# HGRN2 level scores in blocks of 32 by 32 on four column tiles, key steps ahead of the level loop

## The diff under test

`level_blocks` gives the blocks of a level: four diagonal blocks of 32 by 32 for levels -1 to 4, two of 32 by 32 beside the diagonal for level 5, and the one of 64 by 64 as before for level 6. TensorE's matmuls and VectorE's copies follow it: 16 matmuls a level where there were 8, each of half the width on both sides, on four column tiles; and four products or predicated copies of 128 elements a level where there were two of 256. Level 5 takes plain copies. All seven key steps are made ahead of the loop over the levels, where steps 5 to 7 were made inside it, behind levels 1 to 3. Two more areas of `a` are set to zero.

```diff
--- before.py
+++ after.py
@@ -326,6 +326,14 @@
             if m == LEVELS:
                 return sm[:, 16:16 + NC]
             return dt[:, T - (T >> (m - 1)):T - (T >> m)]
+
+        def level_blocks(lv):
+
+            if lv + 1 == LEVELS:
+                return ((0, 64, 64),)
+            if lv + 2 == LEVELS:
+                return ((0, 32, 32), (64, 96, 32))
+            return tuple((32 * j, 32 * j, 32) for j in range(4))
 
         def kdec(m):
 
@@ -1078,14 +1086,13 @@
                                     if lv >= 3:
                                         e.wait_ge(vs["pred"], n * (LEVELS + 1) + (lv - 2))
                                     bank = (lv + 1) % 4
+                                    key = k if lv < 0 else kdec(lv)
                                     for c in range(NC):
-                                        for b in range(1 if lv + 1 == LEVELS else 2):
-                                            s0 = c * CH + 64 * b
-                                            t0_ = s0 + 64 if lv + 1 == LEVELS else s0
-                                            key = k if lv < 0 else kdec(lv)
-                                            query = x1[:, PAD + t0_:PAD + t0_ + 64] if lv < 0 else qd[:, t0_:t0_ + 64]
-                                            last = e.matmul(mx[64 * b:64 * b + 64, bank, 64 * c:64 * c + 64],
-                                                            key[:, s0:s0 + 64], query, start=True, stop=True)
+                                        for row, col, w in level_blocks(lv):
+                                            s0, t0_ = c * CH + row, c * CH + col
+                                            query = x1[:, PAD + t0_:PAD + t0_ + w] if lv < 0 else qd[:, t0_:t0_ + w]
+                                            last = e.matmul(mx[row:row + w, bank, w * c:w * c + w],
+                                                            key[:, s0:s0 + w], query, start=True, stop=True)
                                     last.then_inc(ps["score"], 1)
                             return run
 
@@ -1929,11 +1936,12 @@
                             e.drain()
                             for m in range(1, LEVELS + 1):
                                 tt(fold(m), fold(m - 1)[:, 0::2], fold(m - 1)[:, 1::2], M)
-                                if m <= 4:
-                                    k_step(m)
+                                k_step(m)
                                 e.drain()
 
+                            e.memset(a[32:64, :, 0:32], 0.0)
                             e.memset(a[64:128, :, 0:64], 0.0)
+                            e.memset(a[96:128, :, 64:96], 0.0)
                             if h == FIRST_ML - 1:
                                 gate_copies()
                             e.wait_ge(taken, ht(g, 1))
@@ -1945,20 +1953,16 @@
                                 q_step(lv + 1)
                                 e.drain().then_inc(vs["lev"] if lv + 1 < LEVELS else vs["kw"], 1)
                                 for x in (-1, 0) if lv == 0 else (lv,):
-                                    bank = mx[:, (x + 1) % 4, 0:256].rearrange("p (c t) -> p c t", c=NC)
-                                    for b in range(1 if x + 1 == LEVELS else 2):
-                                        r = slice(64 * b, 64 * b + 64)
+                                    for row, col, w in level_blocks(x):
+                                        r, t = slice(row, row + w), slice(col, col + w)
+                                        bank = mx[r, (x + 1) % 4, 0:w * NC].rearrange("p (c t) -> p c t", c=NC)
                                         if x < 0:
-                                            tt(a[r, :, r], bank[r], bc(ident[r, r], 1, NC), M)
-                                        elif x + 1 == LEVELS:
-                                            e.tensor_copy(a[0:64, :, 64:128], bank[r])
+                                            tt(a[r, :, t], bank, bc(ident[r, t], 1, NC), M)
+                                        elif row != col:
+                                            e.tensor_copy(a[r, :, t], bank)
                                         else:
-                                            mk = lmask[r, 128 * x + 64 * b:128 * x + 64 * b + 64]
-                                            e.copy_predicated(a[r, :, r], bc(mk, 1, NC), bank[r])
+                                            e.copy_predicated(a[r, :, t], bc(lmask[r, 128 * x + col:128 * x + col + w], 1, NC), bank)
                                     e.drain().then_inc(vs["pred"], 1)
-                                if 1 <= lv <= 3:
-                                    k_step(lv + 4)
-                                    e.drain()
                             e.sem_inc(vs["a"], 1)
```

## What the kernel has to compute

```python
def _hgrn2_chunked(q, k, v, log_f, s0):
    def body(s, inp):
        qc, kc, vc, gc = inp
        b = jnp.cumsum(gc, axis=2)
        inter = jnp.einsum('bhtk,bhkv->bhtv', qc * jnp.exp(b), s)
        diff = b[:, :, :, None, :] - b[:, :, None, :, :]
        decay = jnp.exp(jnp.where(mask[:, :, None], diff, -jnp.inf))
        a = jnp.einsum('bhtk,bhsk,bhtsk->bhts', qc, kc, decay)
        intra = jnp.einsum('bhts,bhsv->bhtv', a, vc)
        b_last = b[:, :, -1:, :]
        s_new = (jnp.exp(b_last[:, :, 0, :])[..., None] * s
                 + jnp.einsum('bhsk,bhsv->bhkv', kc * jnp.exp(b_last - b), vc))
        return s_new, inter + intra
...
h = _rmsnorm(x, g_norm) * (1.0 + scale[:, None, :]) + shift[:, None, :]
cols = jnp.split(h @ w_in, np.cumsum(COL_SIZES)[:-1].tolist(), axis=-1)
...
y = x + gate[:, None, :] * (o @ w_out)
```

## The kernel as it stood

| what | before |
|---|---|
| time, median of 3 runs | 2356.12 us (2355.96 to 2357.06) |
| the profiled execution: time, span | 2354.29 us, 2352.5 us |
| TensorE matmul busy | 2297.6 us (98%) |
| VectorE busy | 1288.3 us (55%) |
| GpSimd busy | 937.3 us (40%) |
| level scores, L1087, records | 960, 222 to 228 ns each |
| copy half of a key step, L1914 | 48, 287 ns each |
| TensorE's mean granted clock | 0.993 of full |

### Its profile

The page is one execution under the profiler, slowest core; times in us unless marked ns, Lnnn a source line. Parts: engine busy times, 40 slices in busy tenths (PEclk is TensorE's granted clock), DMA queues, the critical chain, the costliest instruction groups (busy, mean ns, idle before and its releaser), DMA issues.

```text
span 2352.5 us, 50350 instructions
## 1 busy us (share of the span) xinstructions
PE 2297.6 (98%) x21251; PEld 2173.9 (92%) x21251; DVE 1288.3 (55%) x2499; ACT 753.7 (32%) x1219; POOL 937.3 (40%) x668
## 2 busy tenths in 40 slices
PE   5899999999999999999999999999999999999998
PEld 3699999999999999998888999999999999999998
DVE  5465666677776333442127566567667744345444
ACT  2243332333333333421114333233333333334111
POOL 2143343444333444454333333333333344346552
PEclk8999999999999999999999999999999999999999
DMA  9972333555554433368886233355553434433443
GB/s 365 356 228 75 92 92 110 155 155 155 155 155 125 112 104 108 104 196 253 248 285 212 74 92 92 92 156 155 158 160 106 120 98 108 116 95 110 109 119 107
DMA packets 473482, 347.22 MB, mean 148 GB/s; under 512 B 18701, under 2 KB 417513, under 8 KB 471937
## 3 DMA queue, kind: packets, MB, share of 16 engines
q1 hardware_dynamic: 473258, 344.02, 49.9%
HBM read 312.07 MB, written 32.09 MB: 146 GB/s over the span
## 4 chain that ended last, share of the span: by engine, by line
PE 88%; DVE 5%; DMA 3%; DVEq 2%; ACT 1%; issue 1%; POOL 1%; SPq 0%; ACTq 0%; POOLq 0%
PE pj L722 70%; PE mx L728 3%; DMA rows<-in_w_ada 2%; PE mx L1087 2%; PE mx L1113 2%; DVE t L1596 1%; PE mx L843 1%; PE mx L1101 1%; PE mx L809 1%; PE pj L1218 1%; PE mx L1065 1%; PE mx L1115 1%; PE mx L1105 1%; ACT t L1300 1%; PE mx L990 1%
## 5 line engine op out<-in xcount | busy, mean ns | idle before, releaser
L722 PE MATMUL pj<-hh,whi 128*128 128x260 f32 x4928 | 1419.0, 288 | 8.0 <-DVE hl L1596 7.6
L690 POOL TENSOR_TENSOR wlo<-raw,whi 128x512 fp32r<-128x512 f32 x632 | 891.7, 1441 | 1313.7 <-ACT whi L1300 1313.7
L722 PE MATMUL pj<-hl,whi 128*128 128x260 f32 x4928 | 1392.4, 283 | 0.0
L722 PE MATMUL pj<-hh,wlo 128*128 128x260 f32 x4928 | 1389.8, 282 | 0.0
L722 PEld LDWEIGHTS pj<-hh,whi 128*128 128x128 f32 x4928 | 928.5, 188 | 52.5 <-issue 47.1
L722 PEld LDWEIGHTS pj<-hl,whi 128*128 128x128 f32 x4928 | 928.3, 188 | 0.0
L722 PEld LDWEIGHTS pj<-hh,wlo 128*128 128x128 f32 x4928 | 927.9, 188 | 0.0
L1300 ACT ACTIVATE whi<-raw 128x2048 fp32r<-128x2048 f32 x158 | 302.9, 1919 | 250.6 <-PE pj L722 173.3
L1300 ACT ACTIVATE xv<-pj 128x260 f32<-128x260 f32 x188 | 64.7, 383 | 386.4 <-PE pj L722 386.2
L1596 DVE SCALAR_TENSOR_TENSOR o<-pj,mod,t 128x260 f32<-128x260 f32 (+1 forms) x56 | 24.6, 480 | 231.1 <-PE pj L722 215.5
L1300 ACT ACTIVATE t<-t 128x520 f32<-128x520 f32 (+1 forms) x125 | 78.9, 631 | 175.2 <-DVEq L1850 128.6
(11 more groups left out here) (304 smaller groups left out, 2331.4 us busy)
## 6 DMA issues: line engine op xcount, KB each, us to landing
raw<-in_w_in SPq DMA_DIRECT2D x256, 512.0 KB, 5.4
raw<-in_w_out SPq DMA_DIRECT2D x64, 512.0 KB, 5.6
lev<-in_w_ada SPq DMA_DIRECT2D x90, 256.0 KB, 4.9
rows<-in_w_ada SPq DMA_DIRECT2D x22, 1024.0 KB, 12.7
lev<-in_w_ada SPq DMA_DIRECT2D x39, 512.0 KB, 5.9
out<-ss SPq DMA_DIRECT2D x32, 512.0 KB
xv<-in_w_ada SPq DMA_DIRECT2D x25, 512.0 KB, 5.8
y_kept<-o SPq DMA_DIRECT2D x2, 4160.0 KB, 15.8
```

The costliest lines, as they stand in the source:

```text
L690: last = e.tensor_tensor((wlo_third if t == 2 else wlo[:, par, :])[:, cs], w[:, cs], high_of(t)[:, cs].bitcast(F32), ALU.subtract)
L722: last = e.matmul(pj[:, 2 * par + b, 0:HALF], w[:, par, kb * P:(kb + 1) * P], x[:, kb, b * HALF:(b + 1) * HALF], start=(kb == 0 and m == 0 ...
```

## Expected

TensorE, 98% busy and in order, was taken to set the end; -9 (visits) + 7.5 + 0.7 (late product) + 3 (level 2) = +2 us, +3 with GpSimd's stretching, so 2359 us, range 2347 to 2371.

## Measured

The kernel now needs 0.69% more time.

The changed kernel takes 2371.39 us (2370.30 to 2372.15), the one before 2356.04 us beside it: a ratio of 1.0069 (95% interval 1.0058 to 1.0081), so 15.35 us or 0.7% slower. The profiled span grew from 2352.5 to 2368.2 us. TensorE is busy for 2294.3 us, 3.3 us less than before: the work became cheaper, and waiting took its place.

A forecast was written before the change was run, and what follows sets the result against it.

The forecast's parts named there:

- What bounds the kernel: TensorE sets the end: 98% busy, in order, hardly waiting, so every microsecond saved or waited at HGRN2 level scores shows.
- The saving in the visits: TensorE's level scores: 0.25 to 0.32 us a level, over seven levels and eight heads 7 to 11 us saved, say 9.
- The fall-back to 10 ns a record: TensorE's level scores on four tiles: 10 ns a record, from tiny matmuls that started 24 records in 0.24 us.
- The late query product: Before level 0: 2.2 us of key steps and memsets added, TensorE waits about 1.9 us in four heads, 7.5 us.
- all such stretching in the kernel: GpSimd stretching VectorE's operations moves the sum from +2 to +3 us.
- the fourth head of a layer: First query product there has 1.9 us of slack, so the added work costs 0.7 us for both layers.
- Level 2: Four predicated copies take about 1.3 us instead of 0.91; its query comes some 0.4 us late, 3 us over eight heads.
- The key steps in the loop: Key steps leave levels 1 to 3, but VectorE had slack there; no saving in the sum.

## Review

### Why the prediction was wrong: the queue ahead of the query product met GpSimd

The kernel became 15.35 us slower. The main cause is that three key steps of VectorE now stand ahead of the first query product of a head, which the scores of level 0 read. In four of eight heads they run into GpSimd's subtraction, TensorE waits 3.9 us for the product, and its clock falls to 1.2 GHz behind the wait. With the change whole but that subtraction held back until the product was made, the kernel took 2357.68 us, 1.0015 times the time before (1.0005 to 1.0024), where the whole change took 1.0069 times. With the key steps alone moved and the blocks left as they were it took 2376.03 us, 1.0096 times.

The sum from the trace of the changed kernel: TensorE's visits to the level scores save 0.39 us for levels -1 and 0 and 0.23 us for each of levels 1 to 5, 1.54 us a head, so -12.3 us; waits for the level scores +20.3 us; half clock +7.2 us (17.0 us at 1.2 GHz, less 0.9 us of it in which TensorE stood still, times 1 - 0.120 / 0.216, as projection matmuls start 0.216 us apart there and 0.120 us apart elsewhere). That makes +15.2 us, beside a span longer by 15.7 us.

Lines of the kernel before that two of the steps below go by (the query product of the first head; a subtraction and the query product beside it in the second; the key steps inside the loop):

```profile
185.42 0.69 DVE L1590 TENSOR_TENSOR qd<-xv,t 128x512 f32<-128x512 f32 x1 [8.29 <-ACT xv L1300]
...
243.25 1.28 POOL L690 TENSOR_TENSOR wlo<-raw,whi 128x512 fp32r<-128x512 f32 x1 [5.51 <-ACT whi L1300]
243.27 1.82 DVE L1590 TENSOR_TENSOR qd<-xv,t 128x512 f32<-128x512 f32 x1
...
250.34 0.43 DVE L1590 TENSOR_TENSOR lev<-lev,dt 128x256 f32<-128x256 f32 x1
...
252.62 0.43 DVE L1590 TENSOR_TENSOR lev<-lev,dt 128x256 f32<-128x256 f32 x1
```

Step by step:

- **What bounds the kernel** was right. TensorE runs in order with almost no slack, and its waits went into the time one for one.
- **The saving in the visits** was sized at 9 us and is 12.3 us. (The forecast's own terms, 0.43 us a level less 0.25 to 0.32 us, over 56 levels, make 6 to 10 us and not the 7 to 11 us that it gave.) The columns streamed on each column tile do set the pace: twice the matmuls at half the width took 0.23 us less a visit, and level 5, with half the records but as many columns on each tile it uses, takes the same time, 0.58 us against 0.60 us. The fall-back to 10 ns a record was too careful: 32 records lie within 0.46 us, the last 0.195 us of which is one record's own length, so 8.5 ns apart. The Trainium skill ("TensorE: Matmul & The Clock Gate", "Wait — 56ns, not 53.3ns?") says that the starts of two matmuls never lie less than about 25 ns apart, however few their columns. Here, on four column tiles in turn, a matmul of two records takes 17 ns, and the measurement decides.
- **The late query product is the step that failed.** The forecast saw the right place, the right four heads and the right cause, three key steps and two memsets in a queue with 0.3 us of slack, but gave them 2.2 us and so a wait of 1.9 us. The product started 5.1 us later and TensorE waited 3.9 us. The moved work itself was sized well: it makes up the other 2 us of the 5.1. The 3 us that the forecast missed are VectorE's operations that began while GpSimd subtracted: 1.38, 1.08 and 1.35 us instead of 0.29, 0.16 and 0.29 us; the forecast had put 1 us for all such stretching in the kernel. With the subtraction held back they took their usual time and the wait was 0.75 us. A sign of it stood in the profile before: the query product itself took 1.82 us beside GpSimd's subtraction and 0.69 us in the first head, where GpSimd was idle. The forecast took that 1.82 us as the product's price and moved it along, instead of asking what would stand under the subtraction in its place. At its new place the product took only 0.77 us, which is why TensorE's wait is shorter than the product's delay. In the fourth head of a layer the wait was put at 0.35 us and was 1.0 us; there the product slid under the subtraction and took 1.50 us instead of 0.69 us.
- **The clock was left out of the sum.** Four waits of 3.9 us were followed by 17 us at half clock, about 7 us of time. With the subtraction held back the waits in these heads were 0.75 us at level 0 and 1.5 us at level 2, and no such stretch stood behind them. With the key steps alone moved, 15.6 us of waits had 27.2 us at half clock behind them; as its visits saved nothing either, that kernel was the slowest. A wait of 1.8 us in the first head had 3.4 us of half clock behind it in two kernels (the blocks alone, and the change with GpSimd held back) and none in the whole change.
- **Level 2** was put at 3 us over all heads and waited 2.8 us, but the agreement is luck. The narrow copies were priced well: 1.24 us for four, forecast as 1.3, where two wide ones took 0.91 us. The forecast gave every head 0.4 us of waiting for it, and only three heads waited. One wait, of 1.8 us in the first head, stands where two query steps ran beside GpSimd and took 1.47 and 1.11 us, where such a step takes 0.43 us; in the kernel before they took 1.09 and 0.54 us. The two others are 0.5 us each. With the blocks alone changed level 2 waited in all eight heads, 0.5 to 1.8 us, 6.2 us in all.
- **The key steps in the loop** were said to have had slack, and so the move was credited with nothing. They had next to none even before: TensorE never waited for them, but with a key step VectorE took 2.28 us a level (the steps at 250.34 and 252.62 us) without a pause, and TensorE came round every 2.25 us. With the narrow blocks VectorE takes 2.6 us and TensorE 2.03 us: with the blocks alone changed, 31 waits took 17.4 us and the kernel 2361.43 us, 1.0032 times the time before (1.0020 to 1.0045). Neither place is free in the changed kernel.

On the stretched operations, the Trainium skill ("SBUF — State Buffer", "SBUF: two separate sides") says that VectorE and GpSimd share one pair of ports by an exclusive lock, held for a whole instruction, and that on VectorE's side the operations that need it are those in a two-port mode and, against a GpSimd operation that reads SBUF, those with two inputs in SBUF. The trace agrees: each stretched operation, two copies and a fold with two such inputs, ended 0.02 to 0.16 us behind the end of the subtraction it had begun under. The four products and the four predicated copies, which read their scores from PSUM, took 1.19 and 1.23 us beside a subtraction, as they do elsewhere.

What stays open is the kernel with both causes away. The whole change with the subtraction held back still waits 14.7 us for level scores, 9.8 of them at level 2, and so more than the 12.3 us that its visits save; it is 3.3 us slower than the kernel before beside it. Whether another place for that subtraction would turn the 12.3 us saved into a gain was not tried.

### What to carry to other kernels

Work moved ahead "into slack" has to be laid over the other engines' timeline at its new place, and its duration taken from an instance that stands beside the same neighbour, since a copy of 0.29 us became 1.38 us under a GpSimd subtraction. When an in-order bottleneck engine is to wait several microseconds, add the time at the lower clock behind the wait to the wait itself. And splitting blocks for TensorE doubles the operations of the engine that reads them: set that engine's period a stage against TensorE's before taking the saving.

### What the runs showed of the hardware

- Plain fp32 matmuls of 32 columns on four column tiles with new weights each time started 8.5 ns apart a record; a visit of 16 of them took 0.60 to 0.65 us where one of 8, of 64 columns on two tiles, took 0.82 to 0.96 us.
- A short VectorE copy or multiply in SBUF that began under a GpSimd subtraction ended 0.02 to 0.16 us behind it: a fold of 4 elements took 1.08 us where it took 0.16 us before. Operations that read one input from PSUM were not stretched: four predicated copies took 1.23 us beside a subtraction and 1.24 us elsewhere.
- Waits of 3.9 us of TensorE had 3.4 to 6.8 us at 1.2 GHz behind them, about 1.8 us of time each; waits for level scores of 0.5 to 1.5 us had none, and one of 1.8 us in the first head had 3.4 us in two kernels and none in a third. With the key steps alone moved, waits of 3.7 to 4.5 us had 6.8 us behind them each.
